# Two transformer blocks in one kernel: block 2's turns leave TensorE for VectorE squares and DMA moves

**Profile.** One profiled execution on the slowest core, in us unless ns is written; L12 is line 12 of the kernel. 1 busy time (PEld: TensorE's weight loads), 2 busy tenths in 40 slices (PEclk: granted clock), 3 DMA queues, 4 the chain that ended last, 5 costly groups with the idle time before them and its releaser, 6 DMA issues.

```text
span 2667.3 us, 32977 instructions
## 1 busy us (share of the span) xinstructions
PE 2649.5 (99%) x11963; PEld 2203.1 (83%) x11963; DVE 1654.1 (62%) x1661; ACT 1314.2 (49%) x1508; POOL 324.2 (12%) x655
## 2 busy tenths in 40 slices
PE   8999999999999999999999999999999999999999
PEld 7888888888888888888888888888888888888887
DVE  6557676666555656665576545556666666666665
ACT  5446666544444444444454547774454444444443
POOL 1000000222111111111100000002222121212121
PEclk9999999999999999999999999999999999999999
DMA  7555545666666666666675555556666666666664
GB/s 258 185 190 170 173 158 169 205 210 203 200 203 204 197 198 204 204 197 200 206 241 190 189 174 175 172 196 212 209 200 211 201 210 205 205 198 211 204 205 150
DMA packets 274248, 526.28 MB, mean 197 GB/s; under 512 B 18160, under 2 KB 24480, under 8 KB 273792
## 3 DMA queue, kind: packets, MB, share of 16 engines
q1 hardware_dynamic: 251568, 493.98, 56.3%
q0 software_dynamic: 22608, 31.33, 4.2%
HBM read 502.69 MB, written 2.10 MB: 189 GB/s over the span
## 4 chain that ended last, share of the span: by engine, by line
PE 96%; DVE 1%; DMA 1%; ACTq 0%; DVEq 0%; ACT 0%; POOL 0%; issue 0%; SPq 0%; POOLq 0%
PE pair L1735 27%; PE pair L1738 27%; PE pair L1737 27%; PE aux L1737 4%; PE aux L1735 4%; PE aux L1738 4%; PE aux L1758 1%; ACTq L750 0%; PE aux L1886 0%; PE aux L1883 0%; DMA xres<-in_x 0%; DVE arena L1310 0%; POOL arena L524 0%; PE aux L1901 0%; PE aux L1845 0%
## 5 line engine op out<-in xcount | busy, mean ns | idle before, releaser
L1058 DVE TENSOR_TENSOR w_lo<-raw,w_hi 128x1024 fp32r<-128x1024 f32 x944 | 1133.8, 1212 | 835.4 <-ACT w_hi L572 827.7
L572 ACT ACTIVATE w_hi<-raw 128x1024 fp32r<-128x1024 f32 x944 | 985.6, 1051 | 1207.3 <-PE pair L1738 1015.4
L1735 PE MATMUL pair<-w_hi,lhs_hi 128*128 128x512 f32 x2208 | 866.0, 392 | 1.0 <-DVE lhs_lo L1104 0.6
L1738 PE MATMUL pair<-w_hi,lhs_lo 128*128 128x512 f32 x2208 | 860.3, 390 | 0.0
L1737 PE MATMUL pair<-w_lo,lhs_hi 128*128 128x512 f32 x2208 | 859.6, 389 | 0.0
L1738 PEld LDWEIGHTS pair<-w_hi,lhs_lo 128*128 128x128 f32 x2208 | 414.7, 188 | 87.0
L1735 PEld LDWEIGHTS pair<-w_hi,lhs_hi 128*128 128x128 f32 x2208 | 414.9, 188 | 86.2 <-DVE lhs_lo L1104 1.2
L1737 PEld LDWEIGHTS pair<-w_lo,lhs_hi 128*128 128x128 f32 x2208 | 415.0, 188 | 84.9
L1735 PE MATMUL pair<-w_hi,low_hi 128*128 128x512 f32 (+1 forms) x1056 | 409.1, 387 | 1.2 <-DVE low_lo L1455 1.2
L1738 PE MATMUL pair<-w_hi,low_lo 128*128 128x512 f32 (+1 forms) x1056 | 407.6, 386 | 0.0
L1737 PE MATMUL pair<-w_lo,low_hi 128*128 128x512 f32 (+1 forms) x1056 | 407.5, 386 | 0.0
(11 more groups left out here) (211 smaller groups left out, 1125.3 us busy)
## 6 DMA issues: line engine op xcount, KB each, us to landing
raw<-in_w_ff SPq DMA_DIRECT2D x128, 1024.0 KB, 5.1
raw<-in_w_in SPq DMA_DIRECT2D x120, 1024.0 KB, 5.2
raw<-in_w_ffn_gate SPq DMA_DIRECT2D x44, 1024.0 KB, 5.2
raw<-in_w_ffn_up SPq DMA_DIRECT2D x44, 1024.0 KB, 5.2
raw<-in_w_ffn_down SPq DMA_DIRECT2D x44, 1024.0 KB, 5.1
raw<-in_w_out SPq DMA_DIRECT2D x32, 1024.0 KB, 5.2
arena<-arena POOLq DMA_DIRECT2D x624, 32.0 KB, 3.8
raw<-in_w_attn_o SPq DMA_DIRECT2D x16, 1024.0 KB, 5.2
```

Source lines behind the costliest of these rows:

```text
L572: nc.scalar.activation(w_hi[:, at.slot(p, k), :, 0:width], raw[:, at.raw_slot(p, k), 2 * h:2 * h + 2, 0:width], ACT.Copy).then_inc(hi_read ...
L1058: v.tensor_tensor(w_lo[:, at.slot(p, k), :, 0:n], raw[:, at.raw_slot(p, k), 2 * h:2 * h + 2, 0:n], w_hi[:, at.slot(p, k), :, 0:n].bitcast( ...
L1735: nc.tensor.matmul(ps[:, t, 0:n], x_hi, w_hi[:, s, c, 0:n], start=start and ch == 0, stop=False)
L1738: mm = nc.tensor.matmul(ps[:, t, 0:n], x_lo, w_hi[:, s, c, 0:n], start=False, stop=stop and ch == kch - 1)
```

**Old kernel.**

| what | before |
|---|---|
| median of 3 runs | 2668.76 us (2668.2 to 2669.39) |
| the profiled execution's own time | 2668.96 us |
| span of its profile | 2667.3 us |
| TensorE busy | 2649.5 us (99%), granted clock 1.00 |
| VectorE busy | 1654.1 us (62%) |
| ScalarE busy | 1314.2 us (49%) |
| GpSimd busy | 324.2 us (12%) |
| chain that ended last, TensorE's share | 96% |
| starts of neighbouring products in block 2's projection | 0.227 us apart |
| rows of panel 0 multiplied by their gain (VectorE, line 1549) | from 1398.18 us, for 1.23 us |

**Reference program.**

```python
def second_block(x, g_mix, w_in, g_q, g_k, sgu_ln_g, sgu_ln_b, w_spatial, b_spatial, ...):
    h = rms_norm(x, g_mix)
    proj = h @ w_in                                   # 2048 -> 9216
    q, k, v_sb, u, v_sg, gate_a, gate_b = jnp.split(proj, splits, axis=-1)
    q = rms_norm(q.reshape(bsz, seq, 8, 128), g_q)
    k = rms_norm(k.reshape(bsz, seq, 8, 128), g_k)
    o = stick_breaking_attention(q, k, v_sb)          # 8 heads of 128
    u, v_sg = gelu(u), gelu(v_sg)
    # spatial gating over chunks of 128 tokens, 8 groups of 128 channels
    v = layer_norm(v_sg, sgu_ln_g, sgu_ln_b)
    s = u * (einsum('gij,bcjgd->bcigd', masked(w_spatial), v) + b_spatial)
    y_b = s @ w_ob
    y_a = o @ w_oa
    x = x + (sigmoid(gate_a) * y_a + sigmoid(gate_b) * y_b) @ w_out
    h2 = rms_norm(x, g_ff)
    return x + square(relu(h2 @ w_ff1)) @ w_ff2
```

**Change tried.** TensorE's turns of the queries, the keys, the spatial weights and the gated rows go. In their place VectorE flips 32x32 squares, GpSimd issues 16 transfers of 32 KB for each set of 128x1024 values, and ScalarE copies from the result; seven sets in all. The semaphores and buffers of the FFN loop's turns are shared, under new names, and count on through the three stages. The gated rows go in two halves through buffers of their own, one of which lies over the place of `k_head`, so that the first key is copied after both. The loads of block 2's norm gains for the mixer, queries and keys are issued ahead of block 1's FFN loop and not behind it.

```diff
+T_QK, T_WS, T_US, T_FF2 = NB1, NB1 + 4, NB1 + 5, 7
...
-    hid_x = part(4096, 4, 4 * TOK, 32)
-    hid_t = part(5120, 4, 4 * TOK, 32)
+    turn_in = part(4096, 4, 4 * TOK, 32)
+    turn_out = part(5120, 4, 4 * TOK, 32)
+    us_x = part(0, 4, 4 * TOK, 32)
+    us_t = part(1024, 4, 4 * TOK, 32)
...
GpSimd
+            def move(b, first=False, src=turn_in, dst=turn_out):
+                pool.wait_ge(flipped, b + 1)
+                if not first:
+                    pool.wait_ge(moved_taken, b)
+                pool.sem_inc(moving, 1)
                 for f in range(4):
                     for a in range(4):
+                        pool.dma_start(dst[f * 32:(f + 1) * 32, a], src[a * 32:(a + 1) * 32, f]
+                                       ).then_inc(moved, 16)
...
-            move_hid(0, True)
-            with pool.Fori(1, NB1) as b:
-                move_hid(b)
             pool.wait_ge(side_go, 2)
             to_all(gain, g_mix_2[0], "gain")
             to_all(gain_qk[:, 0:SB], g_q_2[0].rearrange("h d -> (h d)"), "qk2")
             to_all(gain_qk[:, SB:2 * SB], g_k_2[0].rearrange("h d -> (h d)"), "qk2")
+            move(0, True)
+            with pool.Fori(1, NB1) as b:
+                move(b)
             pool.wait_ge(side_go, 3)
...
+            for b in range(T_QK, T_US):
+                move(b)
+            for b in range(T_US, T_US + 2):
+                move(b, False, us_x, us_t)
...
ScalarE, panels 1 to 4
-                    hi(at, p, 5, 10)
-                    for t in range(TOK):
-                        act.wait_ge(qk2_turned, 2 * p + t - 1)
-                        nc.scalar.activation(qk_t[:, 4 * p - 4:4 * p, t * P:(t + 1) * P],
-                                             aux[:, t, :].rearrange("p (c t) -> p c t", c=4),
-                                             ACT.Copy).then_inc(qk2_copied, 1)
-                    hi(at, p, 10, 12)
+                    hi(at, p, 5, 12)
+
+                    act.wait_ge(moved, 256 * (T_QK + p))
+                    nc.scalar.activation(hid_rows(qk_t, 4 * p - 4), turn_out.rearrange("p a n i -> p n a i"),
+                                         ACT.Copy).then_inc(moved_taken, 1)
...
ScalarE, panel 9
                     values2(at, 8)
                     hi(at, 9, 4, 6)
-                    for b in range(4):
-                        act.wait_ge(sgu_turned, b + 1)
-                        nc.scalar.activation(act_t[:, 2 * b:2 * b + 2, :],
-                                             aux[:, b, :].rearrange("p (c t) -> p c t", c=2), ACT.Copy)
+                    def gated_half(b):
+                        act.wait_ge(moved, 256 * (T_US + b + 1))
+                        nc.scalar.activation(hid_rows(act_t, 4 * b), us_t.rearrange("p a n i -> p n a i"),
+                                             ACT.Copy).then_inc(moved_taken, 1)
+
+                    gated_half(0)
+                    hi(at, 9, 6, 10)
+                    gated_half(1)
+                    act.drain()
                     next_key(0)
-                    hi(at, 9, 6, 12)
+                    hi(at, 9, 10, 12)
...
VectorE
+            def flip(b, src, dst=turn_in):
                 if b is not None:
+                    dve.wait_ge(moved, b * 256)
+                v.transpose(dst.rearrange("p f n i -> p n f i"), src).then_inc(flipped, 1)
...
-                dve.drain().then_inc(qk2_ready, 1)
+                dve.drain()
+                flip(T_QK + p, by_chunk(qk_rows))
...
-            lo(at, 5, 4, 12)
+            lo(at, 5, 4, 6)
+            dve.wait_ge(loaded["ln"], 48)
+            flip(T_WS, ws_raw.rearrange("p g (f j) -> p g f j", f=4))
+            lo(at, 5, 6, 12)
...
-            dve.drain().then_inc(sgu_rows, 1)
+            dve.drain()
+            flip(T_US, by_chunk(us[:, :, 0:N]), us_x)
             lo(at, 8, 6, 12)
             panel_taken(5)
-            lo(at, 9, 4, 12)
+            lo(at, 9, 4, 6)
+            flip(T_US + 1, by_chunk(us[:, :, N:2 * N]), us_x)
+            lo(at, 9, 6, 12)
...
TensorE
             for p in range(1, 10):
                 gemm(at, p, wide, groups=[0])
                 if p == 8:
                     spatial()
-                if p == 9:
-                    turn_gated()
-                gemm(at, p, wide, groups=[1, 2])
-                if p <= 4:
-                    turn_qk2(p - 1)
-                if p == 5:
-                    turn_spatial()
-                gemm(at, p, wide, groups=[3])
+                gemm(at, p, wide, groups=[1, 2, 3])
```

More of the change, by code:

```diff
@@ L239, in two_blocks @@
     hid = part(3072, TOK, N)
-    hid_x = part(4096, 4, 4 * TOK, 32)
-    hid_t = part(5120, 4, 4 * TOK, 32)
-    turn_x = [hid_x, part(2048, 4, 4 * TOK, 32)]
-    turn_t = [hid_t, part(3072, 4, 4 * TOK, 32)]
+    turn_in = part(4096, 4, 4 * TOK, 32)
+    turn_out = part(5120, 4, 4 * TOK, 32)
+    us_x = part(0, 4, 4 * TOK, 32)
+    us_t = part(1024, 4, 4 * TOK, 32)
+    turn_x = [turn_in, part(2048, 4, 4 * TOK, 32)]
+    turn_t = [turn_out, part(3072, 4, 4 * TOK, 32)]
     BLOCKS = [(r, f, kq) for r, f in ((1, 2), (2, 3), (4, 6), (5, 7)) for kq in range(3)]
@@ L345, in two_blocks @@
     row_moved = [sem(f"row_moved{i}") for i in range(2)]
-    hid_flipped = sem("hid_flipped")
-    hid_moving = sem("hid_moving")
-    hid_moved = sem("hid_moved")
+    flipped = sem("flipped")
+    moving = sem("moving")
+    moved = sem("moved")
     hid_hi_ready = sem("hid_hi_ready")
-    hid_lo_ready = sem("hid_lo_ready")
+    moved_taken = sem("moved_taken")
     qk2_sq = sem("qk2_sq")
-    qk2_ready = sem("qk2_ready")
-    qk2_turned = sem("qk2_turned")
-    qk2_copied = sem("qk2_copied")
     gelu_done = sem("gelu_done")
     ln_done = sem("ln_done")
-    ws_turned = sem("ws_turned")
     ws_ready = sem("ws_ready")
     sgu_mm = sem("sgu_mm")
-    sgu_rows = sem("sgu_rows")
-    sgu_turned = sem("sgu_turned")
     keys_copied = sem("keys_copied")
@@ L515, in _ @@
                 to_all(bias, b_gate[0, bass.ds(u * N, N)], "bias")
-            def move_hid(b, first=False):
-                pool.wait_ge(hid_flipped, b + 1)
+            def move(b, first=False, src=turn_in, dst=turn_out):
+                pool.wait_ge(flipped, b + 1)
                 if not first:
-                    pool.wait_ge(hid_lo_ready, b)
-                pool.sem_inc(hid_moving, 1)
+                    pool.wait_ge(moved_taken, b)
+                pool.sem_inc(moving, 1)
                 for f in range(4):
                     for a in range(4):
-                        pool.dma_start(hid_t[f * 32:(f + 1) * 32, a], hid_x[a * 32:(a + 1) * 32, f]
-                                       ).then_inc(hid_moved, 16)
+                        pool.dma_start(dst[f * 32:(f + 1) * 32, a], src[a * 32:(a + 1) * 32, f]
+                                       ).then_inc(moved, 16)
             def move_rows(n):
@@ L556, in _ @@
                 move_rows(n)
-            with pool.Fori(NB1, NB1 + NB2) as b:
-                move_hid(b)
+            with pool.Fori(NB1 + T_FF2, NB1 + NB2 + T_FF2) as b:
+                move(b)
         @block.scalar
@@ L840, in _, with hid_turn @@
             squares_of(3, at, 3)
-            def hid_turn(b, c0=0):
-                act.wait_ge(hid_moved, b * 256 + 256)
-                nc.scalar.activation(hid_rows(low_hi, c0), hid_t.rearrange("p a n i -> p n a i"),
+            def hid_turn(b, c0=0, first=0):
+                act.wait_ge(moved, (b + first) * 256 + 256)
+                nc.scalar.activation(hid_rows(low_hi, c0), turn_out.rearrange("p a n i -> p n a i"),
                                      ACT.Copy).then_inc(hid_hi_ready, 1)
@@ L946, in _ @@
                     if p == 6:
[L948 to L951, removed]
+                        act.wait_ge(moved, 256 * (T_WS + 1))
+                        nc.scalar.activation(ws_t.rearrange("p g (a i) -> p g a i", a=4),
+                                             turn_out.rearrange("p a n i -> p n a i"),
+                                             ACT.Copy).then_inc(moved_taken, 1)
                         act.drain().then_inc(ws_ready, 1)
@@ L1030, in block2 @@
                 hi(at, 1, 0, 2)
-                hid_turn(i + NB1)
+                hid_turn(i + NB1, 0, T_FF2)
                 hi(at, 1, 2, 4)
@@ L1036, in block2 @@
                 if last:
-                    hid_turn(NB1 + NB2 - 1, 4)
+                    hid_turn(NB1 + NB2 - 1, 4, T_FF2)
                 hi(at, 4, 4, 6)
@@ L1454, in hid_turn, with by_chunk @@
                 dve.wait_ge(hid_hi_ready, b + 1)
-                v.tensor_tensor(hid_rows(low_lo, c0), hid_t.rearrange("p a n i -> p n a i"),
-                                hid_rows(low_hi, c0).bitcast(F32), ALU.subtract).then_inc(hid_lo_ready, 1)
-            def flip_hid(b):
+                v.tensor_tensor(hid_rows(low_lo, c0), turn_out.rearrange("p a n i -> p n a i"),
+                                hid_rows(low_hi, c0).bitcast(F32), ALU.subtract).then_inc(moved_taken, 1)
```

(21 more changed lines are left out.)

**Estimate beforehand.** TensorE was taken to bound the kernel where the change acts. Removed turns save 6.2 us, a wait at the first head gives back 1.1 us: 5.1 us gained, 2663.7 us, range 2662.2 to 2665.8.

**After the run.** Run time stayed within half a per cent, down by 0.15%.

The changed kernel takes 2664.9 us, the median of 20 runs (2663.51 to 2666.53), against 2668.76 us for the kernel before (20 runs, 2667.55 to 2670.7). The ratio is 0.9985, 95% interval [0.9979, 0.9991]: 3.9 us less, 0.15%. The profiled execution took 2663.96 us, one of the shortest of its runs, so its span of 2662.2 us shows about 1 us more gain than the median does.

A forecast was written before the change was run, and what follows sets the result against it.

The forecast's parts named there:

- within 0.2%: Whole kernel: the time stays within 0.2% of the kernel before, chance 0.52.
- the main sum: TensorE's stream: five blocks of eight turns save 4.4 us, sixteen turns for gated rows 1.77 us, 6.2 us in all.
- The first key: First head: the key is copied after the late second gated half, to about 1595.8 us; TensorE waits 0.8 to 1.5 us.
- Queries and keys: Block 2's input projection: sets are in place about 21.4 us into a 21.8 us panel, so no wait.
- slower outcome: Five panels: late moves hold up ScalarE, starving TensorE some 2 us in each; about 2672 us, chance of slower 0.04.
- The side loads: Ahead of the FFN loop, where TensorE has no wait either: they change nothing.
- The sum: Whole kernel: 6.2 us of turns removed less 1.1 us given back at the first head, 5.1 us gained.

**Why the prediction was right, and which step missed.**

The forecast was 2663.7 us with a range of 2662.2 to 2665.8, and "within 0.2%" as the likeliest outcome. Measured were 2664.9 us, 0.15% less than before. The direction, the range and the main sum held; one step was wrong. The range covered it because it left 2.1 us above the forecast, and the missed term is 1.04 us.

**The main cause.** TensorE sets this kernel's time, and the change took 56 turns of 128x128 squares out of its stream. A block of eight turns pushed the next product back by 0.79 us and cost about 0.1 us beyond, sixteen turns cost 1.77 us, 6.2 us in all. Two new waits of TensorE gave back about 2.2 us of it, so the changed kernel kept 3.9 us. With both waits taken out, it took 2661.76 us, 7.0 us under the kernel before, and the stretch from block 1's last mixer rows to block 2's FFN was 6.4 us shorter than before.

The Trainium skill (VectorE: DVE Perf Modes, section "The three transpose paths") gives 390 ns for a 128x128 turn of TensorE in bf16 and 311 ns for VectorE's, and calls the latter a grid of independently turned 32x32 blocks. The trace bears out the second part: 16 moves must follow each flip. The first figure is not the price here, where the turns are in float32: a recorded turn lasts 273 ns, yet eight are passed in 0.79 us, for they overlap.

**The first key, right.** The gated rows are moved in two halves, and the first head's product needs a key that ScalarE copies behind the second half. Said was that this half would land late, that the key would be copied after it, and that TensorE would wait 0.8 to 1.5 us. The product of the first head stood idle for 0.99 us. With the key copied before the second half the kernel took 2663.56 us and that wait was gone, though ScalarE still waited 3.50 us for the same moves. Said was also that the late ScalarE would cost the head nothing more; TensorE had no further wait up to 1625 us.

**Queries and keys, wrong.** Four sets of queries and keys are turned, one in each panel of block 2's input projection, and a panel keeps TensorE for 21.8 us. Said was that a set is in place 21.4 us into its panel, in time for ScalarE's copy at the panel's end, so ScalarE does not wait. It waited 0.16, 1.42, 2.94 and 3.20 us. Two things failed. The way from the flip to the copy was taken as 13 us and was 14.9 us in the first set: the landing took 5.1 us and not 3.8 us, which was the median of the FFN loops' moves before the change, and 0.6 us more lay between the end of the flip and the first issue. And the reckoning was made for one panel alone, with ScalarE's squaring of the values, which starts the norm, on time. But the copy stands in ScalarE's list just ahead of the next panel's squaring. Copy, squaring, norm, flip, moves and the next copy form a loop, which took 22.8 to 23.3 us each time round against TensorE's 21.8 us. Lateness grew panel by panel until, in the fourth, TensorE stood 0.9 us for the low part of a weight piece, the remainder behind its rounded value, which VectorE had still to make; with the slow start of that product it cost 1.04 us.

With the copy moved into the next panel, behind its squaring, the batches of moves started 21.8 us apart, the 0.9 us wait vanished, and the kernel took 2664.07 us. The flips were still there and landing still took 5.2 us, so mending the order was enough. The landing had its part in it, though: with 3.8 us, the old order's loop would have been 21.5 or 21.6 us by the same rows, an estimate that no run tried. The prediction had named this way of losing as its slower outcome, with some 2 us in each of five panels. It came once. The latenesses of the first panels, 0.16 and 1.42 us on ScalarE, did not reach TensorE at all; that they were taken up by the pieces that ScalarE and VectorE prepare ahead of it is likely and not tested.

**The side loads, right.** Said was that they bring nothing. With these loads put back behind the moves of block 1's FFN loop, the kernel took 2665.48 us against 2664.9 us; the medians are 0.6 us apart, their runs overlap almost wholly, and the stretch is the same within 0.1 us.

**The sum.** 6.2 - 1.1 = 5.1 us was forecast. With the missed term it is 6.2 - 1.04 - 1.15 = 4.0 us, beside 3.9 us measured and 4.0 us in the trace's stretch.

**What to carry to other kernels.**

Work taken off the engine that sets the time is worth what it delayed that engine's next instruction, not its own recorded length; read two neighbouring starts. When a short turn is replaced by a chain over three engines and the DMA, ask where its last step stands in an in-order engine's list: whatever stands behind it inherits the chain's latency. And if that step stands ahead of what starts the next chain, compare the whole loop with the period, since an excess of 1 us each time round was a wait of 0.16 us for ScalarE in the first panel here and stopped TensorE in the fourth.

**What the runs showed of the hardware.**

The same 32 KB moves landed in 3.4 us (median) in the FFN loop, 3.6 us in the last panel of block 2's input projection, and 5.2 us in its first panels (1395 to 1495 us), in the changed kernel and, with the copy moved, again 5.2 us. Over such a stretch the mean traffic tells them apart poorly: 212 GB/s with 5.2 us, 201 GB/s with 3.4 us, 194 GB/s with 3.6 us. Over the 13 us of each late batch it was 263 to 274 GB/s, over the 11 us of a batch in the FFN loop (from 1065.7 us, landing in 3.1 us) 247 GB/s. The weight loads of 1 MB beside the late batches took longer as well, a median of 6.4 us from issue to landing against 5.0 us in the same stretch before the change. What makes them late was not tried. The issue of 16 moves took 7.8 to 8.0 us wherever it ran in one piece.

In two of the profiled executions TensorE stood idle for 2.00 and 1.79 us in block 2's FFN, and its granted clock was 0.66 from 2005 to 2010 us, as it went on, with products 0.43 us apart; these executions took 2666.21 and 2666.89 us. In the changed kernel's it stood for 1.33 us in the same place and the clock stayed at 1.00.
